# Expert layer of a two-block transformer: dense expert stage replaced by gathered expert rows

## The chip, the cores and the metric

One core of one Trainium2 chip runs the whole program in one launch. The time is device microseconds for one execution. The engines are TensorE (PE), VectorE (DVE), ScalarE (ACT), GpSimd (POOL) and SyncE (SP); 16 DMA engines move data between HBM and SBUF.

## The reference

512 tokens of width 1024 pass through two transformer blocks in float32. The first has modulated norms, windowed attention beside a gated convolution, and an expert layer; the second has latent attention, a gated linear recurrence and two feed-forward layers. Only the expert layer is touched here. It picks, for each token and each of 8 heads, 16 of 16384 experts through two small key tables, and sums the picked value rows with a gelu weight:

```
q = (hf @ w_query).reshape(t, PEER_HEADS, D_KEY)
s1, s2 = scores of the two halves of q with peer_keys1, peer_keys2   # 128 keys each
v1, i1 = lax.top_k(s1, 16);  v2, i2 = lax.top_k(s2, 16)
sc, ci = lax.top_k(v1[..., :, None] + v2[..., None, :], 16)          # of 256 pairs
idx    = e1 * 128 + e2                                               # the expert's number
gates  = softmax(sc)
a      = gelu(einsum('td,thkd->thk', hx, peer_u[idx]))
out    = einsum('thk,thkd->td', gates * a, peer_v[idx])
```

`peer_u` and `peer_v` are 16384 x 1024 float32 tables of 64 MB each. Each token uses 128 rows of either.

## The kernel before, in words

**Layout.** Activations lie transposed, feature on partition: `X` is [128, 8, 512] (8 blocks of 128 features by 512 tokens). `A` is one SBUF tensor of 74 planes of [128, 512], reused stage by stage; `ps` is PSUM, 8 banks of [128, 512]. `TB` = 4 blocks of 128 tokens.

**Weights.** All weights come as 128 x 1024 tiles of 512 KB through a ring of four (`ring`), loaded by SP. POOL splits each tile into a high and a low part (`whi`, `wlo`; `split`), activations are split by ScalarE and VectorE, and `three` multiplies high by high, high by low and low by high, accumulating in PSUM. A tile of 8 blocks is 24 matmuls of 128 x 128 by 512 columns.

**The dense expert stage.** After the query projection and the key scores, VectorE routes a token block: `top_half` and `top_halves` find the 16 best keys of each half, `route` the 16 best pairs, their two key numbers and the gates. Meanwhile PE computes the products of all 16384 rows of `peer_u` with all tokens, 128 tiles (`expert_up`, `up_step`); ScalarE takes the gelu and stores it to HBM (`gelu_map`). For each token VectorE builds two one-hot matrices from the routing, PE multiplies them into a 128 x 128 map of gates, and ScalarE stores these (`gate_map`). Then the maps come back from HBM in order of experts (`load_mixed`), VectorE multiplies them (`mix`), the product is split (`high_mixed`, `low_mixed`), and `expert_down` multiplies it with all 128 tiles of `peer_v` into all eight PSUM banks. The result is scaled and added to `X` (line L1972), and the final norm of the block follows.

**Order.** Each engine has one instruction stream written out by hand; semaphores tie them. ScalarE's gelu, its stores and the exponentials of the gates (`EXPS`) stand in one fixed order. POOL's stream in this stretch is splits alone.

Of the kernel before, what the change touches and what calls it, by code (L numbers as in the profile page):

```python
# [26 lines left out]
P = 128  # L27
# [12 lines left out]
EARLY = (14, 12, 12, 10)  # L40
TURNING = 2
EXPS = (11, 5, 5, 5)
AMONG = (16, 16, 16, 16)
# [9 lines left out]
PARTS = [("w_in", 19), ("w_out", 8), ("w_query", 16), ("keys", 2), ("up", NKEY), ("down", NKEY)]  # L53
# [12 lines left out]
PRODUCTS = [("w_in", 19), ("w_out", 8), ("w_query", 16), ("keys", 16), ("up", NKEY)]  # L66
# [31 lines left out]
PARTS_AT = dict(mixed=(32, 36), norm1=(0, 8), mix=(0, 8), norm2=(0, 8), x_mla=(0, 8),  # L98
# [20 lines left out]
def build(nc, stream, ada_w, x_in, params, positions, ple_in, out, gate_map, gelu_map):  # L119
    with ExitStack() as ctx:  # L120
# [13 lines left out]
        def overlay(name, first, n, dt):  # L134

            with nc.sbuf_tensor(f"{name}_before", [P, first, T], dt) if first else ExitStack():
                with nc.sbuf_tensor(name, [P, n, T], dt) as t:
# [4 lines left out]
                 for name, n in SPLITS + [("mixed", 4)]}  # L142
        grid = ps[:, 3, 0:P]
        hots = overlay("hots", 69, 2, F32)
# [72 lines left out]
        route_turned = sem("route_turned")  # L217
        route_taken = sem("route_taken")
        onehot_ready = sem("onehot_ready")
        onehot_free = sem("onehot_free")  # L220
        gate_bank_free = sem("gate_bank_free")
        gate_stored = [sem(f"gate_stored{q}") for q in range(4)]
        gelu_stored = [sem(f"gelu_stored{i}") for i in range(2)]
        ring_loaded = [sem(f"ring_loaded{i}") for i in range(8)]
        gates_loaded = [sem(f"gates_loaded{i}") for i in range(2)]
        mixed_ready = sem("mixed_ready")
        mixed_hi = sem("mixed_hi")
        mixed_lo = sem("mixed_lo")
        sums_ready = sem("sums_ready")
# [78 lines left out]
        def ada_bank(part):  # L308
# [9 lines left out]
        STAGE = 16  # L318
        SCORES = 48
        GELU = 72  # L320
        UR, GR = 16, 24
        gate_ring = A[:, GR:GR + 8, :].rearrange("p (h x) t -> p h (x t)", h=2)\
            .rearrange("p h (b n) -> p h b n", b=TB)
        accf = A[:, 64:72, :].rearrange("p a t -> p (a t)")
        staging = A[:, STAGE:STAGE + 32, :].rearrange("p a t -> p (a t)").rearrange("p (i t) -> p i t", i=NKEY)
        turned = accf[:, 2048:2048 + 4 * P].rearrange("p (a t) -> p a t", a=4)
        hot2, hot1 = (hots[:, a, :].rearrange("p (s i) -> p s i", s=4) for a in range(2))
        routed = accf[:, 1664:2048].rearrange("p (a t) -> p a t", a=3)
# [103 lines left out]
        def _(pe):  # L432
# [160 lines left out]
            pe.sem_inc(onehot_free, 4)  # L593
# [124 lines left out]
            ps_gates = ps[:, 6:8, :].rearrange("p b (t i) -> p b t i", t=4)  # L718

            def up_step(t, i, s, k):  # L720

                p = PROD["up"] + t + s
                if k == 0:
                    tile_in(FIRST["up"] + t + s, i * 2)
                    pe.wait_ge(bank_free, i * 2 + p + 1)
                wh, wl = (x[(FIRST["up"] + t + s) % SPLIT][:, k, :] for x in (whi, wlo))
                begun, last = three(ps[:, p % 2, :], (wh, wl), (hi("norm2", k), lo("norm2", k)), k == 0, k == KC - 1)
                if k == 0:
                    begun.then_inc(tiles_started, 1)
                if k == KC - 1:  # L730
                    last.then_inc(product_ready, 1)

            def expert_up(first, n):

                def pair(i):
                    for s in range(2):
                        for k in range(KC):
                            up_step(first, i, s, k)

                if n == 2:  # L740
                    pair(0)
                else:
                    with pe.Fori(0, n // 2) as i:
                        pair(i)

            done = 0
            for tb in range(TB):
                expert_up(done, EARLY[tb])
                done += EARLY[tb]
                pe.wait_ge(route_ready, tb + 1)  # L750
                for a in range(3):
                    last = nc.tensor.transpose(ps[:, 2, a * P:(a + 1) * P], routed[:, a, :], ident[:])
                last.then_inc(route_turned, 1)
                expert_up(done, TURNING)
                done += TURNING
                toks = P // AMONG[tb]
                with pe.Fori(0, AMONG[tb] // 2) as i:
                    for s in range(2):
                        for k in range(KC):
                            up_step(done, i, s, k)  # L760
                            for m in range(toks // KC):
                                at = s * toks + k * toks // KC + m
                                tok = tb * P + at
                                pe.wait_ge(onehot_ready, i * (2 * toks) + tok + 1)
                                if at % 4 == 0:
                                    pe.wait_ge(gate_bank_free, i * (toks // 2) + tok // 4 + 1)
                                out_ = ps_gates[:, at // 4 % 2, at % 4, :]
                                mm(out_, hot2[:, at % 4, :], hot1[:, at % 4, :], start=True, stop=True)\  # L768
                                    .then_inc(onehot_free, 1)
                done += AMONG[tb]  # L770
            expert_up(done, NKEY - done)


            pe.wait_ge(bank_free, 2 + PROD["up"] + NKEY)
            pe.wait_ge(gate_bank_free, 2 + P)
            pe.wait_ge(route_taken, TB)

            def expert_down(n0, i=0):

                for s in range(4):  # L780
                    n = n0 + s
                    t = FIRST["down"] + n
                    wh, wl = tile_in(t, i * 4)
                    pe.wait_ge(mixed_lo, i * 4 + n + 1)
                    for d in range(8):
                        begun, last = three(ps[:, d, :], (wh[:, d, :], wl[:, d, :]), (hi("mixed", s), lo("mixed", s)),
                                            n == 0, n == NKEY - 1)
                        if d == 0:
                            begun.then_inc(tiles_started, 1)
                        if n == NKEY - 1:  # L790
                            last.then_inc(sums_ready, 1)

            expert_down(0)
            with pe.Fori(0, NKEY // 4 - 2) as i:
                expert_down(4, i)
            expert_down(NKEY - 4)
            pe.wait_ge(residual_ready, RES["peer"] + 4)
            pe.wait_ge(sums_ready, KC)
            pe.sem_inc(tiles_started, 1)
# [288 lines left out]
        def _(act):  # L1088
# [44 lines left out]
            act.sem_inc(gate_bank_free, 2)  # L1133
# [129 lines left out]
            def gelu_one(n0, s, i=0, waits=True):  # L1263

                n, p = n0 + s, PROD["up"] + n0 + s
                if waits:
                    act.wait_ge(gelu_stored[s], i * 16 + 16 * (n // 2))
                act.wait_ge(product_ready, i * 2 + p + 1)
                fn(plane(GELU + s), ps[:, p % 2, :], ACT.Gelu).then_inc(bank_free, 1)
                act.wait_ge(bank_free, i * 2 + 2 + p + 1)  # L1270
                act.dma_start(gelu_map[bass.ds(i * 2 + n, 1)].rearrange("i j t -> j i t"),
                              A[:, GELU + s:GELU + s + 1, :]).then_inc(gelu_stored[s], 16)

            def gelu_out(n0, i=0, waits=True):
                for s in range(2):
                    gelu_one(n0, s, i, waits)

            def store_gates(tb, q):

                act.wait_ge(gate_bank_free, 2 + 32 * (tb + 1))  # L1280
                g = slice(q * NKEY // 16, (q + 1) * NKEY // 16)
                r = slice(q * NKEY // 4, (q + 1) * NKEY // 4)
                act.dma_start(gate_map[g, :, tb, :].rearrange("g j n -> j g n"),
                              staging[:, r, :].rearrange("p (g i) t -> p g (i t)", i=4)).then_inc(gate_stored[q], 16)


            ps_gates = ps[:, 6:8, :].rearrange("p b (t i) -> p b i t", t=4)
            done = 0
            for tb in range(TB):
                for k in range(EARLY[tb]):  # L1290
                    gelu_one(done + k // 2 * 2, k % 2, waits=done + k >= 2)
                    if tb and k < 4:
                        store_gates(tb - 1, k)
# [9 lines left out]
                else:  # L1303
                    for q in range(4):
                        act.wait_ge(gate_stored[q], 16 * tb)
# [40 lines left out]
            for q in range(2):  # L1346
                act.wait_ge(gate_stored[q], 16 * TB)
# [1192 lines left out]
```

## Time and profile before

| | |
|---|---|
| Median of 2 runs | 3379.61 us (3377.99 and 3381.23) |
| Span of the profiled execution | 3378.9 us |
| PE busy | 3274.0 us, 97% |
| VectorE busy | 1952.9 us, 58% |
| POOL busy | 1936.7 us, 57% |
| Moved by DMA | 438.30 MB, mean 130 GB/s |

No time of its own is given for the profiled execution; its span lies between the two runs. Busy times are sums over instructions. Matmuls are pipelined and their ends are modelled, so the durations of neighbouring matmuls overlap, and a length is better read between the starts of two instructions than from a sum of durations.

### The profile page before, as it was taken

How to read it: one execution, taken by the hardware profiler on the slowest of the kernel's cores; microseconds unless marked ns; L12 is line 12 of the kernel's file. 1: busy time of each engine (PE TensorE's matmuls, PEld its weight loads, DVE VectorE, ACT ScalarE, POOL GpSimd, SP SyncE). 2: the span in 40 equal slices, each digit the busy share in tenths (PEclk: the TensorE clock that was granted, in tenths of full speed). 3: DMA queues.
4: the chain of work that ended last, by engine and by line, in shares of the span. 5: the costliest groups of instructions: out<-in, count | busy, mean ns of one | idle time of the engine just before them, and what ended most of it. 6: DMA issues, size and time to landing. Idle time of an engine off the chain costs nothing. (4 is left out here: it accounts for less than half of the span.)

```text
span 3378.9 us, 44826 instructions
## 1 busy us (share of the span) xinstructions
PE 3274.0 (97%) x15420; PEld 2658.8 (79%) x15420; DVE 1952.9 (58%) x3122; ACT 796.6 (24%) x1357; POOL 1936.7 (57%) x1152
## 2 busy tenths in 40 slices
PE   6999999999999999999999998999999999899998
PEld 5767888888888878888888766788877888688886
DVE  8762659485885557777777344423236788533225
ACT  2232222121222111111111243322124554222103
POOL 5435654646455566666666432466656665366674
PEclk9999999999999999999999999999999999999999
DMA  7322333636353575555555210222222111122232
GB/s 288 150 75 81 118 126 117 228 109 235 111 221 121 181 260 198 190 198 189 188 189 197 75 57 32 81 96 96 100 87 87 63 63 51 63 93 98 95 106 75
DMA packets 141178, 438.30 MB, mean 130 GB/s; under 512 B 13600, under 2 KB 13728, under 8 KB 136864
## 3 DMA queue, kind: packets, MB, share of 16 engines
q1 hardware_dynamic: 82544, 301.62, 25.3%
q10 hardware_dynamic: 58544, 135.55, 11.4%
q8 instruction: 49, 0.80, 0.1%
q14 instruction: 41, 0.34, 0.0%
HBM read 367.91 MB, written 69.21 MB: 129 GB/s over the span
## 5 line engine op out<-in xcount | busy, mean ns | idle before, releaser
L2279 POOL TENSOR_SCALAR whi<-ring 128x1024 fp32r<-128x1024 f32 x510 | 555.2, 1089 | 1384.6 <-issue 665.4
L2281 POOL TENSOR_TENSOR wlo<-ring,whi 128x1024 fp32r<-128x1024 f32 x510 | 1300.0, 2549 | 42.6
L443 PE MATMUL ps<-norm_hi,whi 128*128 128x512 f32 x1288 | 551.1, 428 | 2.7 <-POOL wlo L2281 1.5
L445 PE MATMUL ps<-norm_hi,wlo 128*128 128x512 f32 x1288 | 505.2, 392 | 0.0
L444 PE MATMUL ps<-norm_lo,whi 128*128 128x512 f32 x1288 | 503.6, 391 | 0.0
L443 PE MATMUL ps<-mixed_hi,whi 128*128 128x512 f32 x1024 | 399.1, 390 | 2.7 <-DVE mixed_lo L1958 2.7
L444 PE MATMUL ps<-mixed_lo,whi 128*128 128x512 f32 x1024 | 399.1, 390 | 0.0
L445 PE MATMUL ps<-mixed_hi,wlo 128*128 128x512 f32 x1024 | 398.9, 390 | 0.0
L1954 DVE TENSOR_TENSOR A<-A 128x512 f32<-128x512 f32 x128 | 353.9, 2765 | 20.8 <-DMA A<-gate_map 20.0
L443 PE MATMUL ps<-mix_hi,whi 128*128 128x512 f32 x744 | 290.7, 391 | 0.0
L445 PE MATMUL ps<-mix_hi,wlo 128*128 128x512 f32 x744 | 289.4, 389 | 0.0
L444 PE MATMUL ps<-mix_lo,whi 128*128 128x512 f32 x744 | 289.4, 389 | 0.0
L1919 DVE TENSOR_SCALAR hots<-ps,A 128x128 f32<-128x128 f32 x512 | 179.3, 350 | 187.7 <-PE ps L768 95.3
L445 PEld LDWEIGHTS ps<-norm_hi,wlo 128*128 128x128 f32 x1288 | 242.4, 188 | 52.9
L443 PEld LDWEIGHTS ps<-norm_hi,whi 128*128 128x128 f32 x1288 | 244.6, 190 | 37.1 <-issue 6.1
L444 PEld LDWEIGHTS ps<-norm_lo,whi 128*128 128x128 f32 x1288 | 244.7, 190 | 30.1 <-issue 0.7
L1958 DVE TENSOR_TENSOR mixed_lo<-A,mixed_hi 128x512 fp32r<-128x512 f32 x128 | 137.3, 1072 | 205.8 <-ACT mixed_hi L1334 205.8
L2087 DVE TENSOR_TENSOR gated<-A 128x512 f32<-128x512 f32 x44 | 59.0, 1342 | 294.8 <-ACT A L1479 294.8
L768 PEld LDWEIGHTS ps<-hots 128*128 128x128 f32 x1024 | 192.2, 188 | 44.5
L443 PEld LDWEIGHTS ps<-mixed_hi,whi 128*128 128x128 f32 x1024 | 192.5, 188 | 43.1 <-issue 3.1
L445 PEld LDWEIGHTS ps<-mixed_hi,wlo 128*128 128x128 f32 x1024 | 192.6, 188 | 40.1
L444 PEld LDWEIGHTS ps<-mixed_lo,whi 128*128 128x128 f32 x1024 | 192.6, 188 | 40.0
(350 smaller groups left out, 5283.6 us busy)
## 6 DMA issues: line engine op xcount, KB each, us to landing
ring<-stream SPq DMA_DIRECT2D x519, 512.0 KB, 3.2
gelu_map<-A ACTq DMA_DIRECT2D x128, 256.0 KB, 2.1
gate_map<-A ACTq DMA_DIRECT2D x16, 2048.0 KB, 11.9
A<-gelu_map ACTq DMA_DIRECT2D x128, 256.0 KB, 3.1
A<-gate_map ACTq DMA_DIRECT2D x32, 1024.0 KB, 6.4
A<-ada_w SPq DMA_DIRECT2D x10, 2048.0 KB, 7.9
A<-ada_w SPq DMA_DIRECT2D x4, 1024.0 KB, 23.4
X<-x_in SPq DMA_DIRECT2D x1, 2048.0 KB, 20.0
```

Of the source, the lines that this page charges most:

```text
L443: first = mm(out_, lh, rh, start=start, stop=False)
L444: mm(out_, lh, rl, start=False, stop=False)
L445: return first, mm(out_, ll, rh, start=False, stop=stop)
L768: mm(out_, hot2[:, at % 4, :], hot1[:, at % 4, :], start=True, stop=True)\
L1919: v.tensor_scalar(hot2[:, tok % 4, :], grid, turned[:, 1, t], None, ALU.is_equal)
L1954: v.tensor_tensor(a, a, gate, ALU.mult).then_inc(mixed_ready, 1)
L1958: v.tensor_tensor(lo("mixed", n % 4), plane(UR + n % 8), hi("mixed", n % 4).bitcast(F32), ALU.subtract)\
L2087: v.tensor_tensor(gated[:, j, :], plane(SG + j), plane(UU + j), ALU.mult).then_inc(ff_ready, 1)
L2279: g.tensor_scalar(h[:], raw[:], 1.0, 0.0, ALU.mult, ALU.add).then_inc(whi_ready, 1)
L2281: g.tensor_tensor(rest[:], raw[:], h[:].bitcast(F32), ALU.subtract).then_inc(split_ready, 1)
```

## The change

The expert tables are no longer multiplied densely. On the host `peer_u` and `peer_v` are laid side by side as `expert_rows`, 16384 rows of 2048 floats (8 KB). A *row* n of the new stage is one of the 128 picks of a token block: 512 rows in all, and for each of them POOL issues one indirect DMA that brings, for each of the 128 tokens on the partitions, the 8 KB of the expert that the token picked (`gather`). There are nine buffers (`ROWS`), freed by `row_used`.

PE turns the tokens of a block so that token is on partition, into two PSUM banks (`token_rows`). For each row VectorE multiplies the first half of the buffer with the tokens and sums over the columns into one number per token (`dot`). After four rows (`BATCH`) ScalarE takes the gelu of the four columns (`weigh`). VectorE multiplies by the gates (`share`) and adds the second half of each buffer, scaled, to a sum in two other PSUM banks (`add_values`); this runs one group of four behind the dots. At the end of a block ScalarE copies the sum out (`take_sums`), PE turns it back (`turn_out`), and VectorE adds it to `X` (`add_peer`). The routing of block 0 stands ahead of all this; the 143 steps of each later block (`route_step`) are put two by two behind the dots of the block before. The one-hot products, both maps in HBM and the 256 expert tiles of the weight stream go. The rope angles of the second block move into the stage.

```diff
+ROWS = 9
+BATCH = 4
...
+        ROW_PLANES = (0, 4, 8, 12, 24, 28, 32, 36, 40)
...
+        ROUTE_STEPS, EXP_AT = 143, 64
+        ADDED_AT, COPIED_AT = 40, 8
...
-            def up_step(t, i, s, k):
...
-            def expert_up(first, n):
...
-            def expert_down(n0, i=0):
...
+            release(PROD["keys"] + 16)
+            def token_rows(tb):
+                if tb >= 2:
+                    pe.wait_ge(peer_added, tb - 1)
+                for k in range(KC):
+                    last = nc.tensor.transpose(ps[:, token_bank(tb) + k // 4, k % 4 * P:k % 4 * P + P],
+                                               A[:, TMPH + k, tb * P:(tb + 1) * P], ident[:])
+                last.then_inc(tokens_ready, 1)
+            def turn_out(tb):
+                pe.wait_ge(acc_taken, tb + 1)
+                for j in range(KC):
+                    last = nc.tensor.transpose(ps[:, token_bank(tb) + j // 4, j % 4 * P:j % 4 * P + P],
+                                               A[:, OUT_ROWS + 2 * (tb % 2) + j // 4, j % 4 * P:j % 4 * P + P], ident[:])
+                last.then_inc(out_turned, 1)
+            token_rows(0)
+            token_rows(1)
+            for tb in range(1, TB):
+                turn_out(tb - 1)
+                if tb < TB - 1:
+                    token_rows(tb + 1)
+            turn_out(TB - 1)
...
+            def take_sums(tb):
+                act.wait_ge(row_used, (tb + 1) * P)
+                if tb >= 2:
+                    act.wait_ge(out_turned, tb - 1)
+                at = OUT_ROWS + 2 * (tb % 2)
+                fn(A[:, at:at + 2, :], ps[:, sum_bank(tb):sum_bank(tb) + 2, :], ACT.Copy).then_inc(acc_taken, 1)
...
+            def weigh(n0):
+                act.wait_ge(dots_ready, n0 // BATCH + 1)
+                here = of_block(n0, BATCH)
+                fn(gelus[:, here], dots[:, here], ACT.Gelu).then_inc(gelu_ready, 1)
...
-                        gelu_one(done, s, i)
...
-            def load_mixed(m, i=0):
...
-            def high_mixed(n, i=0, load=True):
...
+                for s in range(0, P, BATCH):
+                    weigh(tb * P + s)
+                    if tb and s == COPIED_AT:
+                        take_sums(tb - 1)
+                    if tb + 1 < TB and s == EXP_AT:
+                        exp_gates(tb + 1)
...
+                elif k == 9:
+                    own.do(v.scalar_tensor_tensor(out=routed[:, 0, :], in0=routed[:, 0, :], scalar=float(NKEY),
+                                                  in1=routed[:, 1, :], op0=ALU.mult, op1=ALU.add))
+                elif k == 10:
+                    own.do(v.tensor_copy(index[:, tb * P:(tb + 1) * P], routed[:, 0, :]))
...
+            def dot(tb, s):
+                n = tb * P + s
+                if s == 0:
+                    dve.wait_ge(tokens_ready, tb + 1)
+                dve.wait_ge(rows_loaded[n % ROWS], 16 * (n // ROWS + 1))
+                u = row_buffer(n)[:, 0:D]
+                ins = v.scalar_tensor_tensor(out=u, in0=u, scalar=1.0,
+                                             in1=ps[:, token_bank(tb):token_bank(tb) + 2, :].rearrange("p a t -> p (a t)"),
+                                             op0=ALU.mult, op1=ALU.mult, accum_out=dots[:, of_block(n, 1)])
+                if s % BATCH == BATCH - 1:
+                    ins.then_inc(dots_ready, 1)
+            def share(n0):
+                dve.wait_ge(gelu_ready, n0 // BATCH + 1)
+                here = of_block(n0, BATCH)
+                v.tensor_tensor(shares[:, here], gelus[:, here], gates[:, n0:n0 + BATCH], ALU.mult)\
+                    .then_inc(share_ready, 1)
+            def add_values(n0):
+                tb = n0 // P
+                dve.wait_ge(share_ready, n0 // BATCH + 1)
+                if n0 % P == 0 and tb >= 2:
+                    dve.wait_ge(acc_taken, tb - 1)
+                if n0 == 0:
+                    dve.wait_ge(bank_free, 2 + PROD["keys"] + 16)
+                acc = ps[:, sum_bank(tb):sum_bank(tb) + 2, :].rearrange("p a t -> p (a t)")
+                for n in range(n0, n0 + BATCH):
+                    values, by = row_buffer(n)[:, D:2 * D], shares[:, of_block(n, 1)]
+                    if n % P == 0:
+                        ins = v.tensor_scalar(acc, values, by, None, ALU.mult)
+                    else:
+                        dve.wait_ge(row_used, n)
+                        ins = v.scalar_tensor_tensor(out=acc, in0=values, scalar=by, in1=acc, op0=ALU.mult, op1=ALU.add)
+                    ins.then_inc(row_used, 1)
...
+            for i in range(ROUTE_STEPS):
+                route_step(0, i)
             for tb in range(TB):
-                route(tb)
...
-                for tok in range(P):
...
-            def mix(n, i=0):
...
-            def low_mixed(n, i=0):
...
+                for s in range(P):
+                    dot(tb, s)
+                    n = tb * P + s
+                    if s % BATCH == BATCH - 1 and n >= BATCH:
+                        share(n - 2 * BATCH + 1)
+                        add_values(n - 2 * BATCH + 1)
+                    if tb + 1 < TB:
+                        route_step(tb + 1, 2 * s)
+                        route_step(tb + 1, 2 * s + 1)
+                    if tb and s == ADDED_AT:
+                        add_peer(tb - 1)
+                    if tb == TB - 1 and s == ROPE_AT:
+                        rope_angles()
+            share(T - BATCH)
+            add_values(T - BATCH)
+            add_peer(TB - 1)
...
+            def gather(n):
+                if n % P == 0:
+                    pool.wait_ge(route_ready, n // P + 1)
+                if n >= ROWS:
+                    pool.wait_ge(row_used, n - ROWS + 1)
+                g.indirect_dma_start(out=row_buffer(n), out_offset=None, in_=expert_rows,
+                                     in_offset=bass.IndirectOffsetOnAxis(ap=index[:, n:n + 1], axis=0))\
+                    .then_inc(rows_loaded[n % ROWS], 16)
...
+                if name == "dqkv":
+                    pool.wait_ge(product_ready, PROD["keys"] + 16)
+                    for row in range(T):
+                        gather(row)
...
-    u = a["peer_u"].reshape(NKEY, P, KC, P).transpose(0, 2, 3, 1)
-    parts["up"] = u.reshape(-1, P, P)
-    parts["down"] = a["peer_v"].reshape(NKEY, P, KC, P).transpose(0, 2, 1, 3).reshape(-1, P, P)
...
+        "expert_rows": np.ascontiguousarray(np.concatenate([a["peer_u"], a["peer_v"]], axis=1)),
```

## Rows read from the trace of the kernel before

**Rows 1.** The page, parts 1 and 2: busy time; tenths in 40 slices.

```profile
PE 3274.0 (97%) x15420; PEld 2658.8 (79%) x15420; DVE 1952.9 (58%) x3122; ACT 796.6 (24%) x1357; POOL 1936.7 (57%) x1152
...
PE   6999999999999999999999998999999999899998
...
DMA  7322333636353575555555210222222111122232
```

**Rows 2.** Groups by line, PE, whole span (busy us, mean ns | idle before).

```profile
L443 PE MATMUL ps<-norm_hi,whi 128*128 128x512 f32 x1288 | 551.1, 428 | 2.7 <-POOL wlo L2281 1.5 <-ACT A L1269 0.8 <-ACT A L1095 0.4
...
L443 PE MATMUL ps<-mixed_hi,whi 128*128 128x512 f32 x1024 | 399.1, 390 | 2.7 <-DVE mixed_lo L1958 2.7
```

**Rows 3.** Timeline, VectorE, first routing (start us, us; idle before).

```profile
370.63 3.19 DVE L1835 MAX8 A<-A 128x8 f32<-128x128 f32 x16 [91.47 <-ACT A L1095]
...
408.52 0.27 DVE L1880 TENSOR_TENSOR A<-A 128x128 f32<-128x128 f32 x1
...
410.22 2.29 DVE L1894 TENSOR_TENSOR A<-A,ps 128x2048 f32<-128x2048 f32 x1
412.54 2.29 DVE L1897 TENSOR_TENSOR A<-A 128x2048 f32<-128x2048 f32 x1
...
421.84 2.29 DVE L1900 TENSOR_REDUCE A<-A 128x128 f32<-128x2048 f32 x1
444.74 0.29 DVE L1903 TENSOR_REDUCE A<-A 128x8 f32<-128x128 f32 x1 [20.62 <-ACT A L1297]
...
445.30 0.76 DVE L1907 TENSOR_TENSOR A<-A 128x128 f32<-128x128 f32 x1
```

**Rows 4.** Line L1972, the stage's last update of X (first, last start us).

```profile
L1972 DVE SCALAR_TENSOR_TENSOR X<-ps,ada,X x8: 749/751/751, 1893.7 to 1898.5; 128x512 f32<-128x512 f32 x8
```

**Rows 5.** Windows: the stage, two stretches of transfers (last: PEclk, DMA, GB/s).

```profile
426.00:1899.00 1473.00, 1469.25 (x6966) 1228.90 (x6964) 1003.75 (x1948) 241.49 (x400) 891.64 (x493) 1.00 0.51 178
10.00:35.00 25.00, 9.50 (x62) 9.53 (x63) 20.78 (x16) 6.08 (x10) 13.64 (x20) 1.00 0.99 397
1183.00:1198.00 15.00, 14.56 (x65) 11.72 (x63) 1.38 (x2) 1.54 (x3) 9.34 (x5) 1.00 1.03 412
```

**Rows 6.** Groups by form, VectorE, whole span.

```profile
L1666 DVE SCALAR_TENSOR_TENSOR A<-A,cs 128x1024 f32<-128x1024 f32 x42 | 77.2, 1837 | 4.3 <-DMA A<-ada_w 0.8
...
L2186 DVE SCALAR_TENSOR_TENSOR A<-A,dec,ps 128x128 f32<-128x128 f32 x48 | 16.5, 344 | 1.4
...
L1711 DVE SCALAR_TENSOR_TENSOR ps<-ps,win_mask 128x1024 f32<-128x1024 f32 x6 | 7.4, 1231 | 16.5 <-PE ps L628 16.5
```

**Rows 7.** Timeline, VectorE, seven updates of 512 columns without waits between them.

```profile
268.26 4.69 DVE L1596 SCALAR_TENSOR_TENSOR A<-X,small,ps 128x512 f32<-128x512 f32 x7
```

**Rows 8.** Groups by form, ScalarE: reading an accumulator; a 1024-column copy out of PSUM.

```profile
L1183 ACT ACTIVATION_READ_ACCUMULATOR A<-ps,small 128x1 f32 x32 | 6.6, 207 | 0.0
...
L1194 ACT ACTIVATE A<-ps 128x1024 f32<-128x1024 f32 x6 | 6.1, 1025 | 43.2 <-PE ps L659 43.2
```

**Rows 9.** DMA view, us 1300 to 1800: queues; issues (KB each, us to landing).

```profile
q10 hardware_dynamic: 16515, 47.96, 29.1%
q1 hardware_dynamic: 13247, 48.24, 27.9%
...
A<-gate_map ACTq DMA_DIRECT2D x23, 1024.0 KB, 6.4
```

**Rows 10.** Tile gate_map in the same stretch: its issues, and the landings.

```profile
L1327 ACTq DMA_DIRECT2D A<-gate_map x23: 339/339/402, 1317.4 to 1796.1; - x23
...
DMA to landing us min/median/max: 4.8/6.4/8.1
```

**Rows 11.** Groups by form, POOL: the second pass of a split.

```profile
L2281 POOL TENSOR_TENSOR wlo<-ring,whi 128x1024 fp32r<-128x1024 f32 x510 | 1300.0, 2549 | 42.6
```

**Rows 12.** Groups by line, PE: transposes of 128 columns.

```profile
L914 PE MATMUL ps<-A 128*128 128x128 f32 x160 | 21.5, 281 | 5.3 <-ACT A L1427 5.3
```

**Rows 13.** Windows: PE after an early idle stretch.

```profile
36.00:52.00 16.00, 13.69 (x50) 8.62 (x50) 10.79 (x19) 9.35 (x16) 0.00 (x0) 0.68 0.71 264
```

More of the change, by code:

```diff
@@ L39 @@
 TOPK = 16
[L40 to L43, printed above, removed]
+ROWS = 9
+BATCH = 4
 FF = 22
@@ L50 @@
 LEVELS = 6
-PARTS = [("w_in", 19), ("w_out", 8), ("w_query", 16), ("keys", 2), ("up", NKEY), ("down", NKEY)]
+PARTS = [("w_in", 19), ("w_out", 8), ("w_query", 16), ("keys", 2)]
 PARTS += [("dqkv", 6), ("uv", 2), ("qk", 6), ("w_o", 8)]
@@ L733, in expert_up @@
-            def expert_up(first, n):
[L735 to L776, printed above, removed]
-            def expert_down(n0, i=0):
[L780 to L791, printed above, removed]
@@ L1274, in gelu_out @@
[L1274 to L1284, printed above, removed]
@@ L1330, in high_mixed @@
-            def high_mixed(n, i=0, load=True):
-                act.wait_ge(mixed_ready, i * 8 + n + 1)
-                if n >= 4:
-                    act.wait_ge(tiles_started, i * 8 + FIRST["down"] + n - 2)
-                fn(hi("mixed", n % 4), plane(UR + n % 8), ACT.Copy).then_inc(mixed_hi, 1)
-                if load and n >= 4:
-                    act.wait_ge(mixed_lo, i * 8 + n - 3)
-                    load_mixed(n + 4, i)
-            last = NKEY - 8
-            assert done == last
@@ L1809, in _, with top_half @@
             total = accf[:, 1536:1544]
+            top_iv = top_i.rearrange("p (h k) -> p h k", h=8)
+            pair = best.rearrange("p (h f) k -> p h f k", f=2)
+            best_ff = best_f.rearrange("p (h f) k -> p h f k", f=2)
             def scores_of(tb):
                 return A[:, SCORES + 4 * tb:SCORES + 4 * tb + 4, :].rearrange("p a t -> p (a t)")
-            def top_half(tb, h, k):
+            def top_half(tb, k, h):
                 s = scores_of(tb).rearrange("p (h n) -> p h n", h=16)
+                if k == 0 and h == 0:
+                    taken("keys", 8 + tb * 2 + 1)
+                    own.wait()
                 if k:
-                    own.wait()
+                    own.wait(own.n - 15)
                 if k == 0:
@@ L1850, in route, with top_pair @@
-            def route(tb):
+            def top_pair(tb, k, h):
                 four = scores_of(tb)
-                own.wait()
-                own.do(v.tensor_copy(best_f, best_i))
-                pair = best.rearrange("p (h f) k -> p h f k", f=2)
                 cand4 = four.rearrange("p (h a b) -> p h a b", h=8, a=TOPK)
                 cand = four.rearrange("p (h n) -> p h n", h=8)
-                for h in range(8):
+                if k:
+                    own.wait(own.n - 7)
+                elif h == 0:
+                    own.wait()
+                if k == 0:
@@ L1893, in route @@
[L1893 to L1898 removed]
+                own.wait()
@@ new lines, in add_peer @@
+            def add_peer(tb):
+                dve.wait_ge(out_turned, tb + 1)
+                cols = slice(tb * P, (tb + 1) * P)
+                for j in range(KC):
+                    ins = v.scalar_tensor_tensor(out=X[:, j, cols], in0=ps[:, token_bank(tb) + j // 4,
+                                                                           j % 4 * P:j % 4 * P + P],
+                                                 scalar=ada_col(GATE2, j), in1=X[:, j, cols], op0=ALU.mult, op1=ALU.add)
+                    if tb == TB - 1:
+                        ins.then_inc(residual_ready, 1)
+                    elif j == KC - 1:
+                        ins.then_inc(peer_added, 1)
@@ new lines, in rope_angles @@
+            def rope_angles():
+                ang, k, r = plane(ANG), plane(ANG + 1), plane(SIN)
+                dve.wait_ge(pos_loaded, 16)
+                own.do(v.tensor_copy(ang, plane(POS).bitcast(I32)))
+                own.wait()
+                own.do(v.tensor_scalar(ang, ang, col("inv_freq"), None, ALU.mult))
+                own.wait()
+                own.do(v.tensor_scalar(k, ang, 1.0 / (2.0 * np.pi), None, ALU.mult))
+                own.wait()
+                own.do(v.tensor_scalar(k, k, ROUND, None, ALU.add))
+                own.wait()
+                own.do(v.tensor_scalar(k, k, -ROUND, None, ALU.add))
+                own.wait()
+                for c in TWO_PI:
+                    own.do(v.scalar_tensor_tensor(out=ang, in0=k, scalar=-c, in1=ang, op0=ALU.mult, op1=ALU.add))
@@ L1906, in route @@
+                own.do(v.scalar_tensor_tensor(out=k, in0=ang, scalar=-1.0, in1=ang, op0=ALU.mult, op1=ALU.max))
                 own.wait()
-                v.tensor_tensor(g_ap, g_ap, total.unsqueeze(2).broadcast_to([P, 8, TOPK]), ALU.mult)\
-                    .then_inc(route_ready, 1)
-            top_halves(0)
+                v.tensor_scalar(plane(COS), k, -1.0, float(np.pi / 2), ALU.mult, ALU.add).then_inc(rope_in, 1)
+            for i in range(ROUTE_STEPS):
+                route_step(0, i)
@@ L1937, in _ @@
-            own.wait()
-            for c in TWO_PI:
-                own.do(v.scalar_tensor_tensor(out=ang, in0=k, scalar=-c, in1=ang, op0=ALU.mult, op1=ALU.add))
-                own.wait()
-            own.do(v.tensor_scalar(ang, ang, float(np.float32(3.1415925)), float(np.float32(-3.1415925)), ALU.min,
-                                   ALU.max))
-            own.wait()
-            own.do(v.tensor_scalar(r, ang, 1.0, None, ALU.mult))
-            own.do(v.scalar_tensor_tensor(out=k, in0=ang, scalar=-1.0, in1=ang, op0=ALU.mult, op1=ALU.max))
@@ L1970, in _ @@
-            for j in range(KC):
-                dve.wait_ge(sums_ready, j + 1)
-                v.scalar_tensor_tensor(out=X[:, j, :], in0=ps[:, j, :], scalar=ada_col(GATE2, j), in1=X[:, j, :],
-                                       op0=ALU.mult, op1=ALU.add).then_inc(residual_ready, 1)
+                for s in range(P):
[11 more added lines that the diff above has]
+                        rope_angles()
```

312 lines of the change are left out of this document (93 added, 219 removed).

## The prediction

> **What bounds the kernel now.** I read the page first: its busy line says that TensorE works 97% of the span and VectorE 58%, and the slices that TensorE is at 9 tenths nearly everywhere while the DMA engines have room [rows 1]. Then the groups on PE, to see which part of that is the replaced stage. The three matmuls of a step (high by high, high by low, low by high) stand in three groups of equal count; in the `norm` groups 1024 of 1288 are the up-projection, the `mixed` groups are the down-projection, and they wait for almost nothing [rows 2]. The stage is therefore PE's. What matters is its length on the clock, since the modelled matmul durations overlap. It begins where block 0's routing ends. The routing runs from 370.63, when the keys are copied out, to the last reduce, which ends at 421.84 + 2.29 = 424.13; then VectorE sits 20.62 us for the exponentials, which ScalarE runs late in its fixed order, and three short operations end at 446.06 [rows 3]. The stage ends with the eighth update of `X`, 1898.5 + 0.75 = 1899.25 [rows 4]. Between 426 and 1899 PE is busy 1469 of 1473 us at full clock, and the DMA engines half of it [rows 5].
>
> **What is removed.** All 6144 expert matmuls, their splits on POOL, the one-hot work and the maps' way through HBM go. ScalarE no longer has a queue ahead of the exponentials, so the 20.62 us wait goes too. The changed routing has two short operations more before its 0.29, 0.2 and 0.76 us ones: I let it end at 426.0. So 1899.25 - 426.0 = 1473.2 us leave the span, and whatever the gathered stage takes comes in. 512 rows (one slot of 128 tokens each) share it: break-even is 1473/512 = 2.88 us a row.
>
> **What VectorE does for a row.** A dot reads 1024 columns in SBUF and 1024 in PSUM; an add reads SBUF and PSUM and writes PSUM. The nearest row is the mask update over 1024 columns of PSUM: 1.23 us. The scalar-column update wholly in SBUF has a mean of 1.84 [rows 6]; it reads two SBUF tensors, and the PSUM form is nearer to what is added. I take 1.23 and keep 1.84 as a far end. Updates without waits start closer than they last: seven of 512 columns take 4.69 us, so starts are (4.69 - 0.74)/6 = 0.66 apart, 0.08 less than one lasts [rows 7]. Each add waits for the add before it, as two dependent routing operations do, whose starts are 2.32 apart at 2.29 each [rows 3]: A = 1.23 + 0.03 = 1.26. The dot also writes out its accumulator. No VectorE row shows that; bounds are 0 and ScalarE's 0.21 for the same thing [rows 8]. I take 0.10: D = 1.33 alone, 1.25 back to back. Per four rows `share` and its waits cost about 0.3. VectorE alone would need 4 x 1.26 + 4 x 1.25 + 0.3 = 10.34 us for four rows, 2.6 a row, before any routing.
>
> **What the transfers do.** A row's gather is 128 x 8 KB, 1.05 MB. With the queues full the trace shows 397 and 412 GB/s [rows 5]; I take 403, X = 2.6 us a gather, 1331 us for all. A load of this very shape exists: the 1 MB load of `gate_map` lands 6.4 us after issue at the median, beside other loads, and 4.8 at best, and occupies ACT's queue for 0.34 us [rows 9, 10]. The new load is issued by POOL from an index list, and no row shows that: both queues in use are hardware ones [rows 9]. For POOL's share g I bound 0.34 (the same shape, other queue) and 2.55 us, the longest thing that POOL does now [rows 11]; I take 1.0, nearer to the row of equal shape. From the add that frees a buffer to the data: L = 0.1 allowed for the semaphore + 1.0 + 4.8 = 5.9 us.
>
> **How the two interlock.** This is where I expect the time to go. Nine buffers sound like nine transfers in flight, but VectorE runs dots a group of four ahead of adds, so eight buffers are held when adds begin. The adds of group g free buffers for rows 4g+9 to 4g+12 one by one; the dots that follow at once need rows 4g+8 to 4g+11. The first is there. The second was freed by the first add, A after the adds began; its data come at A + L = 7.2 us, the third's and fourth's each X later since three transfers share the engines: A + L + 2X = 12.4. Then comes the last dot, `share`, and the next adds. The period is P = A + L + 2X + D + 0.3 = 1.26 + 5.9 + 5.2 + 1.33 + 0.3 = 14.0 us for four rows, 3.5 a row, against VectorE's own 10.34. While POOL waits for `row_used`, only later gathers and the `dqkv` splits stand behind it, and PE needs those after the stage; SP's queue and ACT's are not moved past it.
>
> **Routing of blocks 1 to 3** stands between dots, so it fills VectorE's waits of 14.0 - 10.34 = 3.7 us a period. Steps up to the gate subtraction take 370.63 to 408.52 = 37.9 us [rows 3] over 16 periods, 2.4 each: hidden. The last 14 steps take 408.52 to 426.0 = 17.5 us in under two periods: 17.5 - 7 leaves 10.5 to 11 a block, 33 for three. If the waits were not there, all 55 us a block would show. Rope angles and the residual adds of blocks 0 to 2 I put at 5.
>
> **Head and tail.** The first adds start after seven more gathers than the first: 5.9 + 7 x 2.6 + 1.33 + 0.3 = 25.7. After 126 periods come two groups of adds (10.1), a `share` (0.3), ScalarE's copy of 1024 columns (1.0 [rows 8]), eight transposes (8 x 0.28 = 2.2 [rows 12]) and eight updates of 128 columns (8 x 0.34 = 2.7 [rows 6]): 16.3. PE then starts from rest. An early stretch of small matmuls with waits between them has a mean granted clock of 0.68 over 16 us, so 1.2 GHz for much of it and 2.4 for the rest [rows 13]; I allow 16 x (1 - 0.68) = 5 us.
>
> **The sum.** Stage: 25.7 + 126 x 14.0 + 16.3 + 33 + 5 = 1844. Profiled execution: 3378.9 - 1473.2 + 1844 + 5 = 3754.7. Its span lies 0.7 us below the median of the two runs, so 3755 us, 11% slower. Each microsecond of L is worth 126 us. The ends of g and of the landing give L = 0.1 + 0.34 + 4.8 = 5.2 (3670 us) and 0.1 + 2.55 + 6.4 = 9.05 (4135 us); an add of 1.84 instead of 1.26 would put 4 x 0.58 less what the waits take up, at most 2.3 us, on a period (290 us).
>
> The Trainium skill, DMA: Bandwidth & Descriptors, section "Anatomy of one DMA — SWDGE (gpsimd) path", fits a DMA issued from GpSimd as 2.0 us plus bytes over 436e3 per us, an estimate of 4.4 us for this gather. The nearest row says 4.8 at best, on another queue; with the page's figures (L = 4.5, X = 2.4) the period is 12.2 and the time would be about 3560. The same page's section "Measured (HBM→SBUF, 128 partitions, SWDGE, issued from GpSimd)" has 6.15 us of engine time for 1 MB; if that were paid by each gather in turn, 512 x 6.15 = 3149 us of stage, about 5060. No row here shows either.
>
> **Rivals.**
> 1. *The gather lands faster than the rows allow for.* With L = 4.9, the best landing and no issue cost, the period is 13.0 and routing's surplus 37: 25 + 126 x 13.0 + 16 + 37 + 5 = 1721 of stage, 3630 us. For it: the transfers of the new stage have the engines to themselves. Against it: nothing in the trace lands 1 MB under 4.8. 13%, spread from 3450 to 3670.
> 2. *Gathers don't overlap, or POOL paces them.* If each takes the median landing in turn, 512 x 6.4 = 3277 us of stage, 5190; if POOL needs 4 us each, P = 1.26 + 8.9 + 8 + 1.33 + 0.3 = 19.8, 4480. For it: no row shows this path, and POOL does all 512 one after the other. Against: loads on the other queues overlap freely [rows 5]. 15%.
> 3. *Not slower: VectorE alone sets the pace.* It decides if data never come late, that is L + 2X at most 3A + 3D = 7.5. Then 128 x 10.34 + 3 x 55 of routing + 30 for head, tail and rope = 1519, 3431 us, 1.5% above; with dots at 1.15, the accumulator free, 3380. For it: 10.34 a period is well founded. Against: 2X alone is 5.2, and no landing is near 2.3. 8%. A gain beyond 2% needs 1400 us of stage, 2.73 a row with routing in it, under what VectorE's rows add up to.
>
> **How the numbers follow.** The forecast, 3670 to 4150, has 64%; its own time is the prediction. 3480 to 4250 takes in most of rival 1 and the near part of rival 2, some 81% in all. A difference of 2% (68 us) is about what a measurement of this kernel can tell from no change. Slower by more: the forecast, rival 2, rival 1 but for a trifle, 0.93. Within 2%: rival 3, 0.05. Faster: 0.02.
>
> **What would show it.** Right, if VectorE's dots sit idle for row landings some 3.5 us in four rows, about 450 us in all; if dots and adds last 1.2 to 1.35 us; if a gather lands near 5.8 us after its issue began and the engines carry about 300 GB/s through a stage of 1840 us; if PE is near idle there. Wrong, if VectorE is busy throughout (rival 3), if POOL shows as busy or as the releaser of the dots' waits (rival 2), if the fourth dot of a group waits no longer than the second (then transfers don't share the engines as I have it), or if an add takes 1.8.

## The result, and the profile after

The changed kernel takes 3794.85 us (median of 2 runs, 3793.34 to 3796.35) against 3379.61 before: a ratio of 1.1226, 95% interval 1.1205 to 1.1247. The forecast was 3755 us, and slower. The profiled execution's span is 3794.5 us, and what follows argues from that one. Of the runs reported below, one of batch2's nine was in a slow state, 4177.79 us at a mean granted clock of 0.581 where the other eight had 0.766 or 0.767, and batch2's ratio leaves it out.

The page of the changed kernel, parts 1 and 2 (busy time; tenths in 40 slices), answers to [rows 1]:

```profile
PE 1769.8 (47%) x8304; PEld 1402.9 (37%) x8304; DVE 2398.6 (63%) x3537; ACT 597.6 (16%) x1101; POOL 1489.8 (39%) x1152
...
PE   7989000000000000000000006989999999999999
...
DVE  7761788767897778976777675353223688742325
...
PEclk9999555555555555555555557999999999999999
DMA  7222477677777777777777772112332211122232
```

PE has almost nothing to do from the fifth slice to the twenty-fourth, at a granted clock of 0.50, its lower level of 1.2 GHz. In those slices no engine is at its limit: VectorE stands at 6 to 9 tenths and the DMA engines mostly at 7. An average like that can come of engines that wait for each other in turn, so the next view is of who waits for whom. Groups of the changed kernel (busy us, mean ns | idle time before them and what ended most of it), the new rows beside [rows 6] and [rows 11]:

```profile
L2226 POOL DMA_INDIRECT A<-expert_rows,A x512 | 480.6, 939 | 1429.5 <-DVE ps L1834 1337.2
L1806 DVE SCALAR_TENSOR_TENSOR A<-A,ps 128x1024 f32<-128x1024 f32 x512 | 622.7, 1216 | 418.9 <-DMA A<-expert_rows,A 418.6
...
L1834 DVE SCALAR_TENSOR_TENSOR ps<-A,ps 128x1024 f32<-128x1024 f32 x508 | 655.3, 1290 | 17.9
```

VectorE's dots (L1806) wait 418.6 us for gathered rows, and POOL's gathers (L2226) wait 1337.2 us for VectorE's adds (L1834): a ring. Its order shows in the timeline of VectorE and POOL over one period late in the stage, with no routing in it (start, duration, engine, line, operation [idle time before it and what ended it]):

```profile
2110.14 5.26 DVE L1834 SCALAR_TENSOR_TENSOR ps<-A,ps 128x1024 f32<-128x1024 f32 x4
2111.70 0.94 POOL L2226 DMA_INDIRECT A<-expert_rows,A  x1 [9.42 <-DVE ps L1834]
2113.03 0.94 POOL L2226 DMA_INDIRECT A<-expert_rows,A  x1 [0.39 <-DVE ps L1834]
2114.35 0.94 POOL L2226 DMA_INDIRECT A<-expert_rows,A  x1 [0.39 <-DVE ps L1834]
2115.31 1.21 DVE L1806 SCALAR_TENSOR_TENSOR A<-A,ps 128x1024 f32<-128x1024 f32 x1
...
2117.22 1.22 DVE L1806 SCALAR_TENSOR_TENSOR A<-A,ps 128x1024 f32<-128x1024 f32 x1 [0.68 <-DMA A<-expert_rows,A]
...
2120.95 1.22 DVE L1806 SCALAR_TENSOR_TENSOR A<-A,ps 128x1024 f32<-128x1024 f32 x1 [2.50 <-DMA A<-expert_rows,A]
...
2123.40 1.22 DVE L1806 SCALAR_TENSOR_TENSOR A<-A,ps 128x1024 f32<-128x1024 f32 x1 [1.23 <-DMA A<-expert_rows,A]
...
2124.74 1.29 DVE L1834 SCALAR_TENSOR_TENSOR ps<-A,ps 128x1024 f32<-128x1024 f32 x1
```

From adds to adds it is 14.60 us for four rows; the middle one of the stage's 126 periods takes 14.46. The first add ends at 2110.14 + 1.29 = 2111.43, POOL issues the gather into that buffer, and the second dot takes its data at 2117.22. The third and fourth dots wait for the buffers that the second and third adds freed. The first dot needs none of them. Windows over the same period, then over all of it and over the stage (length, busy times, then granted clock, DMA share, GB/s):

```profile
2110.75:2113.00 2.25, 0.00 (x0) 0.00 (x0) 2.18 (x3) 0.00 (x0) 0.94 (x1) 0.50 0.00 0
2113.00:2117.22 4.22, 0.00 (x0) 0.00 (x0) 3.50 (x5) 0.00 (x0) 2.81 (x3) 0.50 0.92 297
2117.22:2120.95 3.73, 0.00 (x0) 0.00 (x0) 1.23 (x3) 0.00 (x0) 0.00 (x0) 0.50 0.96 367
2120.95:2123.40 2.45, 0.00 (x0) 0.00 (x0) 1.23 (x2) 0.00 (x0) 0.00 (x0) 0.50 1.01 425
...
2110.14:2124.74 14.60, 0.00 (x0) 0.00 (x0) 10.05 (x13) 0.20 (x2) 3.75 (x4) 0.50 0.77 288
...
421.00:2314.00 1893.00, 12.40 (x51) 10.03 (x52) 1451.71 (x2358) 45.24 (x150) 480.60 (x512) 0.50 0.74 284
```

For 2.25 us of this period nothing moves at all; then the DMA engines are busy for 0.92 to 1.01 of the time, about as in [rows 5], though it takes until the last of these windows for them to move 425 GB/s. A DMA share of 0.74 over the stage is mostly this on and off, not a slow path.

### The profile page after: what moved, and what is told of

It is laid out like the page before. It is cut to its first block and busy times, and to the rows that moved or that the text cites. A ratio compares the mean times of both kernels' runs of the same rounds, so it can differ in the third digit from the quotient of the medians.

```text
span 3794.5 us, 25833 instructions
## 1 busy us (share of the span) xinstructions
PE 1769.8 (47%) x8304; PEld 1402.9 (37%) x8304; DVE 2398.6 (63%) x3537; ACT 597.6 (16%) x1101; POOL 1489.8 (39%) x1152
## 5 line engine op out<-in xcount | busy, mean ns | idle before, releaser
L2226 POOL DMA_INDIRECT A<-expert_rows,A x512 | 480.6, 939 | 1429.5 <-DVE ps L1834 1337.2
L1806 DVE SCALAR_TENSOR_TENSOR A<-A,ps 128x1024 f32<-128x1024 f32 x512 | 622.7, 1216 | 418.9 <-DMA A<-expert_rows,A 418.6
L1834 DVE SCALAR_TENSOR_TENSOR ps<-A,ps 128x1024 f32<-128x1024 f32 x508 | 655.3, 1290 | 17.9
L2201 POOL TENSOR_TENSOR wlo<-ring,whi 128x1024 fp32r<-128x1024 f32 x254 | 649.4, 2557 | 21.2
L2199 POOL TENSOR_SCALAR whi<-ring 128x1024 fp32r<-128x1024 f32 x254 | 276.9, 1090 | 839.1 <-issue 379.3
L459 PEld LDWEIGHTS ps<-mix_lo,whi 128*128 128x128 f32 x744 | 139.6, 188 | 29.9 <-issue 0.7
L458 PEld LDWEIGHTS ps<-mix_hi,whi 128*128 128x128 f32 x744 | 139.6, 188 | 29.5 <-issue 0.7
L460 PEld LDWEIGHTS ps<-mix_hi,wlo 128*128 128x128 f32 x744 | 139.6, 188 | 28.9
L458 PE MATMUL ps<-ff_hi,whi 128*128 128x512 f32 x352 | 138.6, 394 | 0.1
L458 PE MATMUL ps<-norm_hi,whi 128*128 128x512 f32 x264 | 106.8, 405 | 0.9 <-ACT A L1053 0.5
```

Source lines behind the costliest of these rows:

```text
L458: first = mm(out_, lh, rh, start=start, stop=False)
L459: mm(out_, lh, rl, start=False, stop=False)
L460: return first, mm(out_, ll, rh, start=False, stop=stop)
L1806: ins = v.scalar_tensor_tensor(out=u, in0=u, scalar=1.0, in1=ps[:, token_bank(tb):token_bank(tb) + 2, :].rearrange("p a t -> p (a t)"), op ...
L1834: ins = v.scalar_tensor_tensor(out=acc, in0=values, scalar=by, in1=acc, op0=ALU.mult, op1=ALU.add)
L2199: g.tensor_scalar(h[:], raw[:], 1.0, 0.0, ALU.mult, ALU.add).then_inc(whi_ready, 1)
```

## The experiments

Three theories were put to the runs. *Buffers*: with nine buffers and four rows to a batch, a gather is released by an add and needed by the dot that follows at once, and the period is add + issue and landing + two more gathers + dot. *Rate*: gathers from an index list run at some 285 GB/s, as the stage's mean says, whatever the buffers. *VectorE*: its own work sets the pace.

**rows8: a buffer less.**

```diff
-ROWS = 9
+ROWS = 8
```

> Eight row buffers in place of nine. Buffer theory: with eight rows held when the adds begin, all four next dots wait for gathers that these adds release, so a period gains one more gather (2.5 to 3.1 us): 17.1 to 17.7 us for four rows, 4100 to 4190 us in all. Rate theory (the gathers run at some 285 GB/s, 3.65 us each, whatever the buffers): 14.6 us, about 3795 us. VectorE theory (its own 10.3 us for four rows set the pace): no change, about 3795 us.

Measured: 4097.72 us, ratio to before 1.2127 (1.2102 to 1.2151). That is 2 us under the buffer theory's lower end; the other two said 3795. VectorE's timeline from one set of adds to the next:

```profile
2411.82 5.26 DVE L1834 SCALAR_TENSOR_TENSOR ps<-A,ps 128x1024 f32<-128x1024 f32 x4
...
2418.87 1.22 DVE L1806 SCALAR_TENSOR_TENSOR A<-A,ps 128x1024 f32<-128x1024 f32 x1 [1.78 <-DMA A<-expert_rows,A]
...
2422.11 1.22 DVE L1806 SCALAR_TENSOR_TENSOR A<-A,ps 128x1024 f32<-128x1024 f32 x1 [2.00 <-DMA A<-expert_rows,A]
...
2424.75 1.22 DVE L1806 SCALAR_TENSOR_TENSOR A<-A,ps 128x1024 f32<-128x1024 f32 x1 [1.41 <-DMA A<-expert_rows,A]
...
2427.22 1.22 DVE L1806 SCALAR_TENSOR_TENSOR A<-A,ps 128x1024 f32<-128x1024 f32 x1 [1.24 <-DMA A<-expert_rows,A]
...
2428.56 5.26 DVE L1834 SCALAR_TENSOR_TENSOR ps<-A,ps 128x1024 f32<-128x1024 f32 x4
```

Now all four dots wait for data, the first one too, and this period is 16.74 us. The total is (4097.72 - 3794.85)/126 = 2.40 us a period above the changed kernel's: one gather.

**rows10: a buffer more.** The tenth lies where the scores of block 0 were.

```diff
-ROWS = 9
+ROWS = 10
...
-        ROW_PLANES = (0, 4, 8, 12, 24, 28, 32, 36, 40)
+        ROW_PLANES = (0, 4, 8, 12, 24, 28, 32, 36, 40, 48)
```

> A tenth row buffer, in the planes of block 0's scores, which are read out by then. Buffer theory: one gather less in the period, 11.5 to 12.1 us for four rows, 3400 to 3510 us in all (the three blocks that also route come nearer to VectorE's own time and gain less). Rate theory: about 3795 us. VectorE theory: about 3795 us.

Measured: 3516.37 us, ratio 1.0403 (1.0386 to 1.0420), just above the upper end given; the other theories said 3795. In VectorE's timeline only the fourth dot still waits, and the period is 1914.59 - 1902.72 = 11.87 us:

```profile
1902.72 5.26 DVE L1834 SCALAR_TENSOR_TENSOR ps<-A,ps 128x1024 f32<-128x1024 f32 x4
...
1910.17 1.22 DVE L1806 SCALAR_TENSOR_TENSOR A<-A,ps 128x1024 f32<-128x1024 f32 x1
...
1913.25 1.22 DVE L1806 SCALAR_TENSOR_TENSOR A<-A,ps 128x1024 f32<-128x1024 f32 x1 [1.86 <-DMA A<-expert_rows,A]
...
1914.59 5.26 DVE L1834 SCALAR_TENSOR_TENSOR ps<-A,ps 128x1024 f32<-128x1024 f32 x4
```

**batch2: the same nine buffers, two rows to a batch.**

```diff
-BATCH = 4
+BATCH = 2
```

> Nine buffers, but two rows to a batch (four held when the adds begin, five in flight or landed). Buffer theory: the landing is hidden behind five other rows and VectorE's own work is left, 2.65 us a row with the share and some 50 us of routing in each of three blocks: about 3446 us (3400 to 3480). Rate theory: 3.65 us a row, about 3795 us, or a little later for twice as many shares. The gather rate would then read about 390 to 410 GB/s in blocks that do not route, against 285.

Measured: 3368.93 us, ratio to before 0.9971 (0.9961 to 0.9982). The whole loss is gone with one constant, and the time is 77 us under what the buffer theory gave, below its range. The group of the dots shows that the wait is gone (10.2 us where it was 418.6), and the last block's timeline that two rows take 1805.94 - 1800.94 = 5.00 us, 2.50 a row and not 2.65 (0.15 us in each of 512 rows makes the 77):

```profile
L1806 DVE SCALAR_TENSOR_TENSOR A<-A,ps 128x1024 f32<-128x1024 f32 x512 | 609.2, 1211 | 10.2 <-DMA A<-expert_rows,A 10.2
```

```profile
1800.94 2.62 DVE L1834 SCALAR_TENSOR_TENSOR ps<-A,ps 128x1024 f32<-128x1024 f32 x2
1803.47 1.21 DVE L1806 SCALAR_TENSOR_TENSOR A<-A,ps 128x1024 f32<-128x1024 f32 x1
...
1804.61 1.22 DVE L1806 SCALAR_TENSOR_TENSOR A<-A,ps 128x1024 f32<-128x1024 f32 x1
...
1805.94 2.62 DVE L1834 SCALAR_TENSOR_TENSOR ps<-A,ps 128x1024 f32<-128x1024 f32 x2
```

The window of us 1500 to 1700, in columns as above:

```profile
1500.00:1700.00 200.00, 1.97 (x8) 1.57 (x8) 196.97 (x290) 12.35 (x43) 72.34 (x78) 0.50 0.99 403
```

Here VectorE is the bound: it is busy for 196.97 of 200 us, with starts 1.14 apart for dots of 1.21 that wait for nothing. The gathers are close behind, since the run called floor below pays 2.49 us for each of them. In the blocks that also route the gathers run at 351 to 361 GB/s (us 500 to 900 and 1000 to 1400), in the last one at 403 (us 1500 to 1700): the routing now shows.

**narrow: a quarter of VectorE's work, the same gathers.**

```diff
-                u = row_buffer(n)[:, 0:D]
+                u = row_buffer(n)[:, 0:256]
...
-                        ins = v.scalar_tensor_tensor(out=acc, in0=values, scalar=by, in1=acc, op0=ALU.mult, op1=ALU.add)
+                        ins = v.scalar_tensor_tensor(out=acc[:, 0:256], in0=values[:, 0:256], scalar=by, in1=acc[:, 0:256],
+                                                     op0=ALU.mult, op1=ALU.add)
```

> The changed kernel, with each dot and each add over 256 of the 1024 columns; the other columns' dots and sums are left out, the gathers stay whole. Buffer theory: only the first add and the last dot lie in the period, each shorter by some 0.8 us: 13.0 us for four rows, about 3600 us. VectorE theory: VectorE's 10.3 us fall to some 3.6, and the gathers would set the pace at 2.5 us each: about 3190 us. Rate theory: about 3795 us.

Measured: 3548.70 us, ratio 1.0505 (1.0474 to 1.0535). Three quarters of the columns left VectorE, and the period falls only from 14.60 to 1712.98 - 1700.00 = 12.98 us, as the buffer theory had it. (The total is 51 us below its 3600. The middle one of its 126 periods takes 12.72 us, which accounts for some 35 of them; the rest may be routing that the waits now hide, which is argued and not shown.) Its timeline:

```profile
1700.00 2.06 DVE L1834 SCALAR_TENSOR_TENSOR ps<-A,ps 128x256 f32<-128x256 f32 x4
1700.76 0.94 POOL L2227 DMA_INDIRECT A<-expert_rows,A  x1 [8.01 <-DVE ps L1834]
...
1706.24 0.42 DVE L1806 SCALAR_TENSOR_TENSOR A<-A,ps 128x256 f32<-128x256 f32 x1 [3.85 <-DMA A<-expert_rows,A]
...
1709.95 0.42 DVE L1806 SCALAR_TENSOR_TENSOR A<-A,ps 128x256 f32<-128x256 f32 x1 [3.28 <-DMA A<-expert_rows,A]
...
1712.44 0.42 DVE L1806 SCALAR_TENSOR_TENSOR A<-A,ps 128x256 f32<-128x256 f32 x1 [2.06 <-DMA A<-expert_rows,A]
```

**floor: the gathers alone.** narrow's edit and batch2's together.

> Two rows to a batch and the same 256 of 1024 columns (the rest of the dots and sums is left out): neither VectorE nor the number of buffers is in the way, and the gathers alone are left. If they run as nine of them did at the start of the stage, 2.48 us each: 421 + 6 + 512 x 2.48 + 10 + 1480 = about 3190 us. Rate theory (3.65 us each): about 3795 us.

Measured: 3211.99 us, ratio 0.9508 (0.9481 to 0.9536). Dots follow each other every 2.49 us (1600.78, 1603.27, 1605.76 in VectorE's timeline), and the window of us 1500 to 1700 reads:

```profile
1500.00:1700.00 200.00, 0.00 (x0) 0.00 (x0) 78.46 (x288) 11.85 (x44) 74.90 (x80) 0.50 1.01 422
```

The total is 22 us above the 3190 given. That settles the rate theory: the path gives 422 GB/s, 2.49 us a gather, once enough gathers are queued.

**pe_sums: the value sums on the idle engine.** Ten buffers, two rows to a batch; PE adds the value rows in PSUM, with a diagonal of shares as the stationary side.

```diff
+            def diagonals(n0):
+
+                dve.wait_ge(gelu_ready, n0 // BATCH + 1)
+                for n in range(n0, n0 + BATCH):
+                    if n >= 4:
+                        dve.wait_ge(row_used, n - 3)
+                    v.tensor_scalar(diags[:, n % 4, :], ident[:], gelus[:, of_block(n, 1)], gates[:, n:n + 1], ALU.mult,
+                                    ALU.mult).then_inc(diag_ready, 1)
...
+                pe.wait_ge(diag_ready, n + 1)
+                for h in range(2):
+                    last = mm(ps[:, sum_bank(tb) + h, :], diags[:, n % 4, :], row_buffer(n)[:, D + h * T:D + (h + 1) * T],
+                              start=at == 0, stop=at == P - 1)
+                last.then_inc(row_used, 1)
```

> The dots stay on VectorE; the value rows are summed by TensorE, which idles in this stage: VectorE builds a 128x128 diagonal of the shares (one two-scalar operation in place of share and add), TensorE multiplies it with the 1024 value columns in two f32 products that add up in PSUM. Ten buffers, two rows to a batch. If the gathers then set the pace at the 2.48 us seen where nine of them queue: 421 + 6 + 512 x 2.48 + 15 + 1480 = about 3190 us, faster than the kernel before. If TensorE stays at the low clock (two products of about 1.7 us): 3.4 us a row, about 3660 us. Rate theory (285 GB/s): about 3795 us.

Measured: 3224.35 us, ratio to before 0.9542 (0.9526 to 0.9558): faster than both kernels, 12 us above floor and 34 above the 3190 given. The window of us 1500 to 1700, first column after the length PE:

```profile
1500.00:1700.00 200.00, 148.93 (x320) 57.96 (x319) 121.13 (x248) 11.84 (x44) 75.50 (x81) 0.99 1.01 422
```

The gathers are the bound (422 GB/s), PE is busy three quarters of the time, and its granted clock is 0.99.

**pe_sums_as_was: the same work on PE, with the case's nine buffers and four rows to a batch.**

```diff
-ROWS = 10
-BATCH = 2
+ROWS = 9
+BATCH = 4
```

> The value sums on TensorE as before, but with the case's own nine buffers and four rows to a batch. Buffer theory: the first row is still released only after all four dots, now by a diagonal (0.38 us) and two products (1.2 to 2.8 us, by the clock), then issue and landing 5.8, two more gathers 5.2 to 6.2, a dot 1.3: 14 to 16.6 us for four rows, 3720 to 4050 us in all, so nothing is gained although VectorE does 3.6 us less. VectorE theory (the adds are what costs): 14.6 less 3.6 = 11.0 us, about 3340 us.

Measured: 4145.21 us, ratio 1.2271 (1.2227 to 1.2314). VectorE theory's 3340 is out, and the buffer theory's own 4050 too low. The timeline says why (PEld is TensorE's weight load, one for each matmul record):

```profile
1602.40 1.11 DVE L1829 TENSOR_SCALAR A<-ident,A 128x128 f32<-128x128 f32 x4
...
1602.79 9.27 PE L761 MATMUL ps<-A 128*128 128x512 f32 x16 [8.14 <-DVE A L1829]
...
1604.66 0.34 PEld L761 LDWEIGHTS ps<-A 128*128 128x128 f32 x1 [0.52 <-issue]
...
1605.52 0.34 PEld L761 LDWEIGHTS ps<-A 128*128 128x128 f32 x1 [0.52 <-issue]
...
1606.85 0.94 POOL L2219 DMA_INDIRECT A<-expert_rows,A  x1 [10.99 <-PE ps L761]
...
1608.03 0.19 PEld L761 LDWEIGHTS ps<-A 128*128 128x128 f32 x1 [0.24 <-issue]
1608.46 0.19 PEld L761 LDWEIGHTS ps<-A 128*128 128x128 f32 x1 [0.24 <-issue]
...
1612.23 1.22 DVE L1817 SCALAR_TENSOR_TENSOR A<-A,ps 128x1024 f32<-128x1024 f32 x1 [6.54 <-DMA A<-expert_rows,A]
...
1619.76 1.11 DVE L1829 TENSOR_SCALAR A<-ident,A 128x128 f32<-128x128 f32 x4
```

Its windows over the first row's products and over the later ones (granted clock third from the end):

```profile
1602.80:1606.40 3.60, 3.60 (x5) 1.53 (x6) 2.90 (x13) 0.00 (x0) 0.00 (x0) 0.50 0.01 2
...
1607.20:1612.00 4.80, 4.80 (x12) 1.88 (x10) 0.00 (x0) 0.00 (x0) 2.46 (x3) 1.00 0.74 261
```

PE has sat idle for 8.14 us and begins at a granted clock of 0.50, its lower level of 1.2 GHz; later in the burst it has 1.00. A row's two products are four matmul records here, with starts 0.85 us apart at first and 0.43 later, so the first row's take 3.4 us where the theory had allowed 1.2 to 2.8. The first gather goes out 1606.85 - 1602.40 = 4.45 us after the share work began, where the adds on VectorE needed 2111.70 - 2110.14 = 1.56. So a second engine that shared the work released later, and the period rose to 1619.76 - 1602.40 = 17.36 us. The mean granted clock over us 1500 to 1700 is 0.75.

## Why the prediction was right, step by step

*The ring of waits* is shown. Taking a buffer away, adding one, and halving the batch move the time as the theory counts gathers (4098, 3516 and 3369 us), while a quarter of VectorE's work leaves 12.98 of 14.60 us. The periods shown are typical: the middle one of each run takes 14.46 us in the changed kernel, 16.91 in rows8, 12.02 in rows10, 12.72 in narrow and 17.47 in pe_sums_as_was. The signs that the prediction named came too: the dots wait 418.6 us in all where 450 was foretold, 0.68 + 2.50 + 1.23 = 4.41 in the period shown where 3.5 was, and the stage moves 284 GB/s where 300 was. The rivals fall with that: VectorE sets the pace only in batch2, and gathers do overlap (floor: one each 2.49 us; POOL's issues 1.33 apart, held by the adds).

*The stage* took 1893.9 us (420.47 to 2314.35) and not 1844. Head, from routing's end to the first adds at 446.61: 26.1 against 25.7. Tail, from the last adds but one at 2298.44: 15.9 against 16.3. Between them lie (2298.44 - 446.61)/126 = 14.70 a period: 14.46 in the middle one, and some 30 us of routing and rope in all where 38 were allowed. The routing shows as it was foretold, in two periods for each later block: they last 17.1 to 17.6 and 20.0 us, 8.2 to 8.6 beyond two ordinary ones, where 10.5 to 11 were allowed. Routing ended 5.5 us sooner than 426.0, and what lies behind the stage took 1480.2 us against 1479.7 [rows 4]: the 5 us for a clock from rest were not lost.

*The period's terms.* The add: 1.26 foretold, 1.29 long, and 5.26 for four. The dot: 1.33 foretold alone; it is 1.22 long, and the share behind it starts 1.15 after it (2123.40 to 2124.55); back to back 1.14 against 1.25. Both are nearest to the row of 1.23 [rows 6], as taken. Share and waits: 0.3 foretold, 2124.74 - 2124.55 = 0.19 measured. L: 5.9 foretold, 2117.22 - 2111.43 = 5.79 measured, made up otherwise: 0.27 to POOL's start, 0.94 of POOL (the estimate was 1.0), 4.58 from there to the dot. No row had shown POOL's share, and the bounds on it were 0.34 and 2.55; that the estimate came so near is in part luck. The nearest row's best, 4.8 [rows 10], served well; its median would have cost 200 us.

*The mis-sized term is 2X*: 5.2 foretold, 2123.40 - 2117.22 = 6.18 measured in the period shown and 5.97 in the middle one of the last block. That is 0.8 to 1.0 us in each of 126 periods, of which the other terms give back 0.3 to 0.4. X itself was nearly right with the queue full, 2.49 against 2.6, and the second of the two intervals is 2.45. The first is 3.73, 1.28 longer, and the windows above show two things in it. Bytes come more slowly, at 367 GB/s against 425. And gathers in flight together don't finish at the rate at which bytes move: when the second dot's row had landed (2117.22), 4.22 x 297 = 1253 KB had moved, 1.2 rows of 1049 KB; when the third dot's had, 2622 KB, 2.5 rows for two landed; at the fourth's, 3663 KB, 3.5 rows for three. So 0.2, then 0.5 and 0.5 of a later row lie ahead of a landing.

The trace's landing records show what a dot waits for. Each gather lands in sixteen parts, as many as there are DMA engines and as its semaphore counts, and a dot starts 0.02 to 0.03 us after the last. The second dot's parts land within 0.37 us (2116.82 to 2117.19); the third's from 2119.84 to 2120.93, half of them by 2120.04. Over the last block, the last part comes 0.3 us after the middle one for the first row of a period and 0.9 for the next three (medians). So the parts of a row fall out of step once several gathers are in flight, and this is about 0.7 of the 1.28 us; the rest goes with the slower bytes. Why the parts fall out of step, and why bytes come more slowly just then, stays open.

The Trainium skill, DMA: Bandwidth & Descriptors, section "Anatomy of one DMA — SWDGE (gpsimd) path", has 2.0 us plus bytes at 436 GB/s; the estimate of 4.4 us from it and the measured 4.58 agree. The time of 3560 us that went with it did not come, since POOL's own 0.94, the 0.27 before it and the later rows' overlap stand beside that figure. The 6.15 us for 1 MB in the Trainium skill, same page, section "Measured (HBM→SBUF, 128 partitions, SWDGE, issued from GpSimd)" is not a price for each of many: floor pays 2.49.

## What to carry to other kernels

Count the buffers that are free when a batch's release begins, not the buffers: here nine less two batches of four left one, and a batch of two left five, which was worth 426 us for one constant. When no engine is near its limit in a stage, look for a ring (each side waiting for the other in the groups), and price it by the middle one of several periods of the timeline before making any engine faster; a shift of work to an idle engine gained 154 us against the kernel before with the buffers mended, and lost 350 against the changed one without. Only then does the new bound show, here the gathers themselves at 422 GB/s.

## What the runs showed of the hardware

- A gather of 128 rows of 8 KB from an index list costs POOL 0.94 us and needs 4.58 us more when the engines are idle; with gathers queued one lands every 2.49 us.
- Reading VectorE's accumulator costs a record of 0.08 us, less than half of ScalarE's [rows 8], and a following dot starts before the last one has ended (1.14 apart, 1.21 long).
- PE's granted clock in the stage was 0.50 where it had only transposes to do, and 0.99 in pe_sums, where it was busy three quarters of the time. In pe_sums_as_was, with bursts of 9 us in 17, it was 0.50 in the first 3.6 us of a burst and 1.00 later, and the starts of matmul records lay 0.85 and 0.43 us apart. So an engine that was fed in bursts was slow just when its first result was awaited.
- A gather lands in sixteen parts. With several in flight the last came 0.9 us after the middle one, where it was 0.3 for the first after a pause.
